# Two of VectorE's steps in another order, and the channel parameters two loads later, in a hybrid encoder block on 8 cores

**Profile.** One profiled execution on the slowest core, in us unless ns is written; L12 is line 12 of the kernel. 1 busy time (PEld: TensorE's weight loads), 2 busy tenths in 40 slices (PEclk: granted clock), 3 DMA queues, 4 the chain that ended last, 5 costly groups with the idle time before them and its releaser, 6 DMA issues.

```text
span 276.4 us, 4137 instructions; the slowest of 8 cores (274.5 to 276.4 us)
## 1 busy us (share of the span) xinstructions
PE 264.4 (96%) x1558; PEld 231.6 (84%) x1558; DVE 245.0 (89%) x291; ACT 224.7 (81%) x351; POOL 12.5 (5%) x10
## 2 busy tenths in 40 slices
PE   8799998999999999999999999999999999999991
PEld 8699997798996887899999888888787888887881
DVE  3676749989999999999999999999898997999974
ACT  5779469699999999899979787779979978775362
POOL 1000000000000000000000000000000042054000
PEclk9889999999999999999999999999999999999998
DMA  6999999999998988999999999979999999999502
GB/s 145 341 312 341 327 340 339 326 339 332 334 334 273 277 229 252 224 263 324 267 320 307 302 338 315 340 219 273 318 326 335 340 337 330 347 338 337 116 0 76
DMA packets 11872, 79.71 MB, mean 288 GB/s; under 512 B 1327, under 2 KB 1839, under 8 KB 2637
## 3 DMA queue, kind: packets, MB, share of 16 engines
q1 hardware_dynamic: 11709, 79.26, 90.4%
q10 hardware_dynamic: 144, 0.20, 0.2%
HBM read 78.93 MB, written 0.52 MB: 287 GB/s over the span
## 4 chain that ended last, share of the span: by engine, by line
DVE 46%; PE 21%; issue 16%; ACT 12%; DMA 3%; DVEq 1%; SPq 0%; ACTq 0%
DVE raw_low L826 19%; DVE conv_b L799 8%; PE main L1175 6%; DVE conv_b L815 6%; ACT w_hi L572 5%; PE main L1183 5%; DMA raw<-weights 3%; PE main L1145 2%; PE main L1139 2%; PE main L1140 2%; DVE conv_a L948 1%; ACT tap_products L558 1%; ACT conv_b L725 1%; ACT conv_b L552 1%; DVE v_lo L934 1%
## 5 line engine op out<-in xcount | busy, mean ns | idle before, releaser
L826 DVE TENSOR_TENSOR raw_low<-raw,w_hi 128x2048 fp32r<-128x2048 f32 x57 | 130.7, 2314 | 7.4 <-ACT w_hi L572 7.2
L572 ACT ACTIVATE w_hi<-raw 128x2048 fp32r<-128x2048 f32 x57 | 107.8, 1911 | 15.2 <-PE main L1145 8.3
L1139 PE MATMUL main<-w_hi,u_parts 128*128 128x512 f32 x128 | 51.2, 400 | 0.0
L1140 PE MATMUL main<-w_hi,u_parts 128*128 128x512 f32 x128 | 50.3, 393 | 0.0
L558 ACT ACTIVATE tap_products<-glu,param 128x128 f32<-128x128 f32 x152 | 47.0, 395 | 3.3 <-DVE conv_b L799 3.2
L1145 PE MATMUL main<-raw_low,u_parts 128*128 128x512 f32 x120 | 32.9, 395 | 0.7 <-DVE raw_low L826 0.6
L1194 PEld LDWEIGHTS main<-u,raw 128*128 128x128 f32 x256 | 29.2, 191 | 0.4
L1194 PE MATMUL main<-u,raw 128*128 128x130 f32 x256 | 29.3, 275 | 0.0
L1139 PEld LDWEIGHTS main<-w_hi,u_parts 128*128 128x128 f32 x128 | 24.1, 188 | 5.1
L1140 PEld LDWEIGHTS main<-w_hi,u_parts 128*128 128x128 f32 x128 | 24.1, 188 | 5.0
L1145 PEld LDWEIGHTS main<-raw_low,u_parts 128*128 128x128 f32 x120 | 22.4, 188 | 6.5 <-DVE raw_low L826 1.5
(11 more groups left out here) (213 smaller groups left out, 397.6 us busy)
## 6 DMA issues: line engine op xcount, KB each, us to landing
raw<-weights SPq DMA_DIRECT2D x65, 1024.0 KB, 13.8
raw_after_a<-weights SPq DMA_DIRECT2D x3, 1024.0 KB, 16.6
raw_after_taps<-weights SPq DMA_DIRECT2D x3, 1024.0 KB, 17.9
raw<-weights SPq DMA_DIRECT2D x2, 512.0 KB, 8.7
mem_columns<-mem_channels SPq DMA_DIRECT2D x1, 1024.0 KB, 23.6
mem_rows<-mem SPq DMA_DIRECT2D x2, 512.0 KB, 21.8
x_gains<-x_own SPq DMA_DIRECT2D x1, 520.0 KB, 3.5
final_gain<-final_g SPq DMA_DIRECT2D x1, 512.0 KB, 19.1
```

What stands on the lines that cost most here:

```text
L572: act.activation(w_hi[:, m % SPLIT_SLOTS, :], raw_chunk(n), ACT.Copy).then_inc(hi_done, 1)
L826: dve.tensor_tensor(w_lo(n), raw_chunk(n), w_hi[:, m % SPLIT_SLOTS, :].bitcast(F32), ALU.subtract).then_inc(lo_done, 1)
L1139: pe.matmul(into, rows_hi[:, at, rows], hi, start=at == 0, stop=False)
L1140: pe.matmul(into, rows_lo[:, at, rows], hi, start=False, stop=False)
```

**Starting point.**

| | us |
|---|---|
| median of 3 runs | 278.68 (277.86 to 279.06) |
| the profiled execution | 278.43 |
| its span, slowest core (core 2) | 276.4 |
| spans of the 8 cores | 274.5 to 276.4 |
| PE busy | 264.4 (96%) |
| DVE busy | 245.0 (89%) |
| ACT busy | 224.7 (81%) |
| POOL busy | 12.5 (5%) |
| memory read | 78.93 MB, 287 GB/s over the span |

**Task.**

```
u    = rmsnorm(x, norm_g)
proj = u @ w_in                       # 1024 -> 12 x 1024 columns:
(b_a, c_a, xin_a, z_a, val_b, gate_b, z_b, q_x, z_x, g_a, g_b, g_x) = split(proj)

ya = silu(z_a) * b_a * causal_dwconv3(c_a * xin_a)            @ w_out_a
yb = val_b * sigmoid(gate_b)
yb = causal_dwconv31(yb) + conv_b_b
yb = silu(z_b) * silu(layernorm(yb, ln_b_g, ln_b_b))          @ w_out_b
mem_n = rmsnorm(mem, mem_norm_g)                              # 256 rows
k, v  = split(mem_n @ w_kv)
yx = silu(z_x) * (softmax(q_x k^T / 16) v), 4 heads           @ w_out_x

h = x + (sigmoid(g_a)*ya + sigmoid(g_b)*yb + sigmoid(g_x)*yx) @ w_o
return rmsnorm(h, final_g)
```

**Change tried.** Two edits. On DVE, for j = 2 and 3, the low part that stood behind the four pieces of `mem_lo` is made in front of them. On SP, the load of `param` is started behind chunk 8 instead of behind chunk 6.

```diff
+PARAMS_AT = 9
@@ sync
             sp.dma_start(mem_columns[:], mem_channels).then_inc(mem_channels_loaded, 16)
-            load(MEMORY_AT)
+            for c in range(MEMORY_AT, PARAMS_AT):
+                load(c)
             sp.dma_start(param[:], params).then_inc(param_loaded, 16)
-            for c in range(MEMORY_AT + 1, MEMORY_ROWS_AT):
+            for c in range(PARAMS_AT, MEMORY_ROWS_AT):
                 load(c)
@@ vector, for j in range(PAIRS)
                 if j >= 2:
+                    split_to(CHUNK_AT[("val", *HALVES[j])] + 2)
                     mem_rest(2 * j - 4)
                     mem_rest(2 * j - 3)
                 pair_ready("val", j, ahead)
```

**After the run.** The edit hardly moved the run time (-0.41%).

The changed kernel takes 277.49 us (median of 18 runs, 276.98 to 278.02), the kernel before 278.61 (median of 18). The ratio is 0.9959, 95% interval 0.9948 to 0.9970: 1.1 us faster (0.8 to 1.4), 0.4%. The forecast was 277.4 us, 1.1 us less.

What follows compares the result with a forecast made beforehand. Chunk 7's load, then ACT and DVE up to the last `glu`, was taken to bound the kernel. 0.85 + 0.25 = 1.10 us less gave 277.4 us; own range 277.0 to 278.3, with all rivals 276.4 to 278.7.

Steps and rivals of the forecast that it cites:

- What bounds the kernel: From chunk 7's load through ACT's rounding and `gate_low` to DVE's row; about one microsecond of span per microsecond of chunk 7.
- The load: 0.85 us: Moving `param` behind chunk 8 brings chunk 7 earlier by 0.85 us, between bounds 0.4 and 1.3.
- The order: 0.25 us: Chunk 7's low part fills DVE's idle time ahead of the first `mem_lo`: 0.25 us, floor 0, top 0.25.
- The cover of chunk 9: ACT waits at most 0.1 to 0.5 us for chunk 9, covered because DVE wants its result at 47.8.
- The rival "slower": Chunk 9 landing late holds DVE's low part and all behind it; at 48.0, net 1.1 us slower, 279.8; chance 0.04.
- PE: Waits of 1.32 and 0.64 us at chunks 7 and 9's low parts go; the one at 84.38 grows to about 1.3.
- 0.2 us of air ahead of the keys: Last `mem_lo` ends at 51.6, PE reaches the keys at 51.87; keys waiting for `mem_lo` would show the forecast wrong.
- The sum: DVE's last `glu` and ACT's first tap come 0.85 + 0.25 = 1.10 us earlier, passed whole to the end.
- the load costs nothing: Rival: `param` does not hold up chunk 7, only the order's 0.25 us are left, about 278.4; chance 0.14.
- it costs 2 us: Rival: the load's place costs much more; core 0's 1.8 us taken whole, with 0.25 makes 2.05 us, 276.5; chance 0.18.
- PE carries its gain through: Rival: DVE has more give behind 53 us, so PE's 1.96 us reach the end, 276.6; chance 0.06.
- Eaten at the end: Rival: the last loads don't move forward, ACT's gain becomes a wait for them, time as before, 278.5; chance 0.06.

**Why the prediction was right, point by point.**

**What bounds the kernel.** Right. The line begins with chunk 7's landing: the last `glu` is 14.67 or 14.68 us behind the start of its rounding on all eight cores of before and 14.32 or 14.33 on seven of eight after, and from there to the end it is 222.8 to 223.4 us in both. Work added to DVE shows in the time of the kernel, and work added to PE doesn't, as long as PE's lead covers it.

**The load: 0.85 us.** The right size. The gap between chunks 6 and 7 is 4.07 us in the mean of 24 cores with the load between them, and 3.19 in the mean of 32 cores without it (the changed kernel and the load alone, two runs each): 0.88 us. Chunk 7 itself came 0.85 and 1.06 us earlier where both orders of the loads ran on one chip. The sum took 0.85 between two bounds, 0.4 and 1.3, that are far apart, so to hit it this closely is in part luck. In time the load alone gave 0.67 us (0.3 to 1.0), which takes in 0.85.

**The order: 0.25 us.** Mis-sized, and outside its own bounds, which were 0 and 0.25. DVE's row became 0.36 us shorter. The 0.25 in the bracket is counted from the end of the gate's sum; but the low part starts 0.40 us behind the start of that sum, before its 0.49 us are over, where `mem_lo` started 0.74 behind. The idle time in brackets leaves out this overlap, so 0.34 us went at this one place.

**The cover of chunk 9.** The step that failed. I wrote that ACT's wait for chunk 9 would be covered because DVE wants that rounding at 47.8. What DVE wants first is `gate_low`, which stands behind the rounding on ACT, and that for the fourth gate's sum, which starts 0.4 us ahead of the low part. On core 1 this cost 0.41 us. It cost nothing in the time, as that core was not the slowest; with the load alone it held up the slowest core, by 0.1 us over the next. The rival "slower" named this load and a landing of 45.8 as the point from which it bites, for a chunk 7 at 37.64. By the two distances measured, 14.33 and 7.03, it bites from 7.30 us behind chunk 7, which is 44.94 there: the rival put it 0.9 us too late. The landing of chunk 8 has a cover too, which the prediction doesn't look at: it bites from 14.33 - 10.16 = 4.17 us behind chunk 7's rounding.

**PE.** Right in kind. Both waits are gone, and on five cores the wait near 84 grew to 1.03 to 1.09 us (forecast about 1.3). The keys are at 52.12 on the slowest core. Counted from chunk 7's rounding they were forecast at 51.87 - 37.64 = 14.23 us and came after 14.00 there, but after 14.00 to 15.50 on the eight cores, so that their mean of 51.88 is as forecast is luck. The 0.2 us of air ahead of the keys was used up on the slowest core: its last `mem_lo` ends at 50.35 + 1.67 = 52.02. With the order alone three cores stood there for 0.21 to 0.25 us. The prediction had called a wait of the keys a sign of being wrong; it cost nothing, since PE's lead was a reserve.

**The sum.** 1.10 us forecast, 1.1 measured. By itself the profiled pair shows less, 0.7 us between the slowest cores and 0.8 in the mean of all. Since 0.1 was missing at the order, and late chunks 8 and 9 were not in the sum, the agreement to a tenth is partly luck.

**The rivals.** That the load costs nothing is refuted by the load alone; that it costs 2 us, by the gaps, with and without the load and with three more; that PE carries its gain through, by the order alone and the two additions. Slower did not happen. Eaten at the end did not either: 223.0 us from the last `glu` to the end in the mean of the cores, 223.1 before.

**What to carry to other kernels.**

Look for the first wait behind which no engine has air, and follow it back over the engines to a load; here a transfer of 148 KB that was not needed before 15 us after chunk 7 stood ahead of chunk 7, the one load that everything waited for. In this queue a load of 148 KB ahead of a critical one cost 0.5 to 0.9 us, one to two times its bytes' share of 0.45, and a long lead of the busiest engine may be worth nothing if the engine that feeds it has none. When a step is brought forward, ask for each load behind it which instruction is the first to wait on it, through the order on the engine in between, and not only who reads its result. Where several loads feed one chain, write down the distance from each to its end: the chain stands behind the latest of them, and the next bound can be read off before the first is removed.

**What I had not expected of the hardware.**

Cores of one run differ by 1.7 us in when the same load lands (chunk 7: 36.8 to 38.5 us before), and this makes up nearly all of their difference in span: what is left from the last `glu` to the end differs by 0.4 us. And an instruction on DVE that waits for nothing starts before its predecessor's time is over (0.40 us behind the start of one that takes 0.49), so that a wait of 0.25 us in the bracket cost 0.34.
